# The bulk fp32r products of a two-block layer kernel read their moving operand from the last column to the first and write their bank in that order

## The chip, the cores and the metric

One NeuronCore of a Trainium2 chip. The metric is device time in microseconds of one execution of the kernel; the median of three runs is given. TensorE is called PE here, its weight loads PEld; VectorE is DVE, ScalarE ACT, GpSimd POOL, SyncE SP.

## What is computed

Two transformer-like blocks, one after the other, over 512 tokens of width 1024 in float32. Cut to the parts whose matrix products matter here:

```python
# first block
proj = einsum('bsd,de->bse', rms_norm(x), w_in)           # 1024 -> 3080
mixed = concat([gated_deltanet(...), multiscale_pool(...), short_gated_conv(...)])
x = x + einsum('bse,ed->bsd', mixed, w_out)
h = rms_norm(x, norm2_g)
x = x + (silu(h @ w_gate) * (h @ w_up)) @ w_down          # 1024 -> 2816 -> 1024
x = x + sigmoid(x @ ple_gate) * (p @ ple_proj)
x = rms_norm(x, final_g)
# second block
mix = token_mixer(rmsnorm(x), ...)                        # mLSTM heads and causal attention, then w_out
x = x + rmsnorm(mix, norm_post_mix)
x = x + rmsnorm(square(relu(rmsnorm(x) @ w_up)) @ w_down) # 1024 -> 4096 -> 1024
```

## The kernel before

Activations are held with features on the 128 partitions and the 512 tokens along the free dimension. Each large product is done on PE in the type fp32r. To keep float32 accuracy, weights and activations are split into a high part, rounded to fp32r, and a low part (the value less its high part), and three products are summed in one PSUM bank: high weight by high activation, low weight by high activation, high weight by low activation.

A plan written ahead (`plan`, lines 81 to 170) lists the weight blocks in the order of use, each of up to 128 x 1024 elements, and the output tiles that each serves, 128 output features by 512 tokens. A block is loaded by a DMA of SP (line 1925) into one of three `raw` buffers, its high part `wh` is written by ScalarE (line 2373), its low part `wl` in two halves by GpSimd (line 1953). Three buffers of `wh` and `wl` are in turn (four late in the second block). On PE the function `gemm` (line 1968) does one output tile: it waits for the low half of its block and for the reader of the bank that it is about to write, then loops over the `nk` slices of 128 input features, and for each issues the three products of lines 1995, 1996 and 1997 into the same bank. The moving operand (`mh`, `ml`: the activations, 128 x 512) is the third argument and the stationary one (a 128 x 128 piece of `wh` or `wl`) the second; each product loads its own weights. Four banks `bank` are used in turn and four `aux` for everything else. The last product of a tile raises `gemm_done`, on which ScalarE or VectorE waits before it reads the whole bank.

Variants of the same loop: `gemm_pair` (line 2026) and `gemm_triple` (line 2001) take two or three tiles slice by slice as the activations come ready, `first_pair` (line 2095) does that for the first two tiles of all, and `last_half` (line 1247) does the last tile in two halves of 256 tokens. `by_token` (line 1014) has the roles turned round: activations are stationary, and the weights move, 256 or 512 columns wide; it isn't touched by the change. Nor are the products in plain float32 (sums over partitions with a matrix of ones, attention scores and values, transposes), which PE does between the tiles. PE executes its instructions in the order written.

All operands on PE are read with a step of one element, but for one stationary operand in the function `mlstm` (lines 1096 to 1098), which repeats one column with step 0.

Of the kernel before, what the change touches and what calls it, by code (L numbers as in the profile page):

```python
# [16 lines left out]
P = 128  # L17
T = 512
D = 1024
KD = D // P  # L20
# [9 lines left out]
NBANK = 4  # L30
# [147 lines left out]
class Plan:  # L178
# [30 lines left out]
    def done(self, kind, idx):  # L209

        return self.at[kind, idx] + 1


def build(nc, ins, out):
    pl = Plan()
    with ExitStack() as ctx:
# [21 lines left out]
        ah = sb("ah", [P, KD, T], F32R)  # L238
        al = sb("al", [P, KD, T], F32R)
# [759 lines left out]
        def tensor_second(pe, gemm, gemm_pair, ssq, transpose4, mlp, state):  # L999
# [247 lines left out]
            def last_half(half, between=None):  # L1247

                _, _, b, col, nk, stride = pl.tiles[LAST]
                pe.wait_ge(wl_ready, 2 * (b + 1))  # L1250
                eng, n = pl.read[LAST - NBANK + half]
                pe.wait_ge(bank_read[eng], n)
                h, l = wh[pl.slot[b]], wl[pl.slot[b]]
                mh, ml = yh[(len(MLP2) - 1) % 2], yl[(len(MLP2) - 1) % 2]
                ps = bank[(LAST + half) % NBANK][:, 0:HALF]
                s = slice(half * HALF, (half + 1) * HALF)
                for k in range(nk):
                    c = slice(k * stride + col, k * stride + col + P)
                    nc.tensor.matmul(ps, h[:, c], mh[:, k, s], start=(k == 0), stop=False)
                    nc.tensor.matmul(ps, l[:, c], mh[:, k, s], start=False, stop=False)  # L1260
                    last = nc.tensor.matmul(ps, h[:, c], ml[:, k, s], start=False, stop=(k == nk - 1))
                    if between and k == nk - 2:
                        between()
                last.then_inc(gemm_done, 1)
# [700 lines left out]
        def _(pe):  # L1965
            state = dict(t=0)

            def gemm(kind, idx, mov=None, ready=None, order=None, part=None, into=None):

                t = state["t"]  # L1970
                k_, i_, b, col, nk, stride = pl.tiles[t]
                assert (k_, i_) == (kind, idx), (k_, i_, kind, idx)
                state["t"] += 1
                pe.wait_ge(wl_ready, 2 * b + 1)
                whole = False
                if t >= NBANK:

                    eng, n = pl.read[t - (NBANK if into is None else 1)]
                    pe.wait_ge(bank_read[eng], n)
                mh, ml = mov or (ah, al)  # L1980
                h, l = wh[pl.slot[b]], wl[pl.slot[b]]
                ps = (bank[t % NBANK] if into is None else into)[:, :]
                if part and part[0] < part[1] - 1:
                    state["t"] -= 1
                for n, k in enumerate(order or range(nk)):
                    if part and n * part[1] // nk != part[0]:
                        continue
                    if ready:

                        pe.wait_ge(ready[0], ready[1] + n + 1)  # L1990
                    c = k * stride + col
                    if c >= block_cols(b) // 2 and not whole:
                        pe.wait_ge(wl_ready, 2 * (b + 1))
                        whole = True
                    nc.tensor.matmul(ps, h[:, c:c + P], mh[:, k, :], start=(n == 0), stop=False)  # L1995
                    nc.tensor.matmul(ps, l[:, c:c + P], mh[:, k, :], start=False, stop=False)  # L1996
                    last = nc.tensor.matmul(ps, h[:, c:c + P], ml[:, k, :], start=False, stop=(n == nk - 1))  # L1997
                if not part or part[0] == part[1] - 1:
                    last.then_inc(gemm_done, 1)

            def gemm_triple(first, fill):

                t = state["t"]
                state["t"] += 3
                for u in range(3):
                    assert pl.tiles[t + u][:2] == (first[0], (first[1][0], first[1][1] + u))
                    pe.wait_ge(wl_ready, 2 * (pl.tiles[t + u][2] + 1))
                    eng, n = pl.read[t + u - NBANK]
                    pe.wait_ge(bank_read[eng], n)
                for k in range(KD):  # L2010
                    c = slice(k * P, k * P + P)
                    pe.wait_ge(ah_ready, KD * fill + k + 1)
                    for u in range(t, t + 3):
                        b = pl.tiles[u][2]
                        ps = bank[u % NBANK][:, :]
                        nc.tensor.matmul(ps, wh[pl.slot[b]][:, c], ah[:, k, :], start=(k == 0), stop=False)
                        nc.tensor.matmul(ps, wl[pl.slot[b]][:, c], ah[:, k, :], start=False, stop=False)
                    pe.wait_ge(al_ready, KD * fill + k + 1)
                    for u in range(t, t + 3):
                        b = pl.tiles[u][2]  # L2020
                        last = nc.tensor.matmul(bank[u % NBANK][:, :], wh[pl.slot[b]][:, c], al[:, k, :], start=False,
                                                stop=(k == KD - 1))
                        if k == KD - 1:
                            last.then_inc(gemm_done, 1)

            def gemm_pair(first, second, ready, order=None, between={}):
# [10 lines left out]
                for n, k in enumerate(order or range(KD)):  # L2037
                    pe.wait_ge(ready[0], ready[1] + n + 1)
                    c = slice(k * P, k * P + P)
                    for u in (t, t + 1):  # L2040
                        b = pl.tiles[u][2]
                        ps = bank[u % NBANK][:, :]
                        nc.tensor.matmul(ps, wh[pl.slot[b]][:, c], ah[:, k, :], start=(n == 0), stop=False)  # L2043
                        nc.tensor.matmul(ps, wl[pl.slot[b]][:, c], ah[:, k, :], start=False, stop=False)  # L2044
                        last = nc.tensor.matmul(ps, wh[pl.slot[b]][:, c], al[:, k, :], start=False, stop=(n == KD - 1))  # L2045
                        if n == KD - 1:
                            last.then_inc(gemm_done, 1)
                    if n in between:
                        between[n]()
# [45 lines left out]
            def first_pair():  # L2095
# [5 lines left out]
                for k, u in [(0, 0), (1, 0), (0, 1), (1, 1)] + [(k, u) for k in range(2, KD) for u in range(2)]:  # L2101
# [4 lines left out]
                    if (k, u) == (4, 0):  # L2106
                        pe.wait_ge(wl_ready, 4)
                    c = slice(k * P, k * P + P)
                    nc.tensor.matmul(bank[u][:, :], wh[u][:, c], zh[:, k, :], start=(k == 0), stop=False)
                    nc.tensor.matmul(bank[u][:, :], wh[u][:, c], zl[:, k, :], start=False, stop=False)  # L2110
                    for j in low.get(k, ()):
                        c = slice(j * P, j * P + P)
                        last = nc.tensor.matmul(bank[u][:, :], wl[u][:, c], zh[:, j, :], start=False,
                                                stop=(j == KD - 1))
                    if k == KD - 1:
                        last.then_inc(gemm_done, 1)
# [958 lines left out]
```

## Time and profile before

| | |
|---|---|
| median of three runs | 1372.46 us (1371.91 to 1372.87) |
| the profiled execution: span from first to last instruction | 1369.8 us |
| PE busy with products | 1296.2 us, 95% |
| VectorE, GpSimd, ScalarE busy | 584.7, 566.8, 507.0 us |
| mean granted clock of PE | 0.974 of full speed |
| DMA | 114.44 MB, mean 84 GB/s |

The profile gives no other time of the profiled execution than its span. A record of a product lasts from the entry of its first column to the write of its last; successive records overlap, so the time that a product costs in a stream is the distance between two starts. Float32 products that are not fp32r appear as two records each.

### The profile page before, as it was taken

To read this page: it belongs to the slowest core of one execution; us is meant where nothing else is said; L and a number is where in the kernel's file an instruction comes from. 1 tells how busy PE (TensorE), PEld (TensorE's weight loads), DVE (VectorE), ACT (ScalarE), POOL (GpSimd) and SP (SyncE) were. 2 spreads that over 40 slices of the span, in tenths; PEclk is the share of its full clock that TensorE was granted. 3 is DMA by queue.
4 is the path that set the end of the run, shared out by engine and by line. 5 is a ranking of instruction groups with operands and counts; after the bars stand their busy time and mean duration, and the time that the engine had idled before them with its cause. 6 is when DMAs were issued, how large, how long until landed. Compare 5 with 4: busy or idle time off the path is not lost.

```text
span 1369.8 us, 15424 instructions
## 1 busy us (share of the span) xinstructions
PE 1296.2 (95%) x6025; PEld 1027.9 (75%) x6025; DVE 584.7 (43%) x841; ACT 507.0 (37%) x782; POOL 566.8 (41%) x429
## 2 busy tenths in 40 slices
PE   7987599999999999999999999889989999999997
PEld 5765587688888888888887865555668888888886
DVE  4983442434114511211385345456477513314223
ACT  5573332634222211221464435545354323224132
POOL 4331244255455554454554432211236444544540
PEclk9999799999999999999999999989999999999999
DMA  6422202232333333332332231101214333333321
GB/s 170 151 62 69 70 17 77 62 108 86 106 93 92 103 98 93 95 105 77 108 95 75 78 61 46 47 18 31 76 47 123 93 99 100 93 93 104 96 62 62
DMA packets 218367, 114.44 MB, mean 84 GB/s; under 512 B 21604, under 2 KB 216368, under 8 KB 218040
## 3 DMA queue, kind: packets, MB, share of 16 engines
q1 hardware_dynamic: 217192, 110.50, 28.4%
q10 hardware_dynamic: 976, 2.90, 0.6%
q8 instruction: 48, 0.79, 0.2%
q14 instruction: 23, 0.19, 0.0%
q0 software_dynamic: 128, 0.07, 0.0%
HBM read 110.03 MB, written 2.38 MB: 82 GB/s over the span
## 4 chain that ended last, share of the span: by engine, by line
PE 77%; DVE 4%; issue 3%; ACT 3%; POOL 3%; SPq 1%; DMA 0%; DVEq 0%; ACTq 0%; POOLq 0%
PE bank L1995 21%; PE bank L1997 21%; PE bank L1996 21%; POOL wl L1953 2%; PE bank L1146 1%; PE aux L1162 1%; PE aux L1075 1%; PE aux L1995 1%; PE bank L1024 1%; PE aux L1087 1%; PE bank L2043 1%; PE bank L1026 1%; PE bank L1025 1%; PE bank L2045 1%; PE bank L2044 1%
## 5 line engine op out<-in xcount | busy, mean ns | idle before, releaser
L1953 POOL TENSOR_TENSOR wl<-raw,wh 128x512 fp32r<-128x512 f32 (+1 forms) x402 | 543.5, 1375 | 739.3 <-ACT wh L2373 739.3
L1995 PE MATMUL bank<-ah,wh 128*128 128x512 f32 x888 | 354.8, 400 | 24.8 <-POOL wl L1953 23.7
L1996 PE MATMUL bank<-ah,wl 128*128 128x512 f32 x888 | 347.7, 392 | 0.0
L1997 PE MATMUL bank<-al,wh 128*128 128x512 f32 x888 | 347.6, 391 | 0.0
L2373 ACT CAST wh<-raw 128x1024 fp32r<-128x1024 f32 (+1 forms) x201 | 208.1, 1038 | 374.9 <-PE bank L1997 362.9
L1995 PEld LDWEIGHTS bank<-ah,wh 128*128 128x128 f32 x888 | 168.0, 189 | 65.9 <-POOL wl L1953 24.7
L1997 PEld LDWEIGHTS bank<-al,wh 128*128 128x128 f32 x888 | 167.8, 189 | 35.6
L1996 PEld LDWEIGHTS bank<-ah,wl 128*128 128x128 f32 x888 | 168.0, 189 | 35.3 <-issue 1.5
L1995 PE MATMUL bank<-yh,wh 128*128 128x512 f32 x488 | 190.7, 391 | 0.1
L1997 PE MATMUL bank<-yl,wh 128*128 128x512 f32 x488 | 190.0, 389 | 0.0
L1996 PE MATMUL bank<-yh,wl 128*128 128x512 f32 x488 | 189.9, 389 | 0.0
L1997 PEld LDWEIGHTS bank<-yl,wh 128*128 128x128 f32 x488 | 91.6, 188 | 19.2
L1995 PEld LDWEIGHTS bank<-yh,wh 128*128 128x128 f32 x488 | 91.6, 188 | 19.2 <-DVE yl L2685 0.5
L1996 PEld LDWEIGHTS bank<-yh,wl 128*128 128x128 f32 x488 | 91.6, 188 | 18.8
L913 DVE TENSOR_TENSOR y<-bank,sg 128x512 f32<-128x512 f32 x22 | 15.2, 691 | 166.6 <-PE bank L1997 161.2
L1831 DVE CAST yh<-y 128x512 fp32r<-128x512 f32 x32 | 34.7, 1085 | 77.8 <-ACT y L1523 77.8
L1846 DVE TENSOR_TENSOR acc<-bank,acc 128x512 f32<-128x512 f32 x23 | 15.9, 691 | 99.3 <-PE bank L1997 99.3
L955 DVE TENSOR_TENSOR x<-bank,x 128x512 f32<-128x512 f32 x24 | 16.6, 691 | 97.7 <-PE bank L1997 97.7
L1519 ACT ACTIVATE rl<-bank 128x512 f32<-128x512 f32 x32 | 19.1, 597 | 92.5 <-PE bank L1997 90.4
L1832 DVE TENSOR_TENSOR yl<-y,yh 128x512 fp32r<-128x512 f32 x32 | 52.2, 1631 | 1.1
L844 ACT ACTIVATE sg<-bank 128x512 f32<-128x512 f32 x22 | 13.1, 597 | 95.2 <-PE bank L1997 90.4
L2693 DVE TENSOR_TENSOR rstd<-rstd,sq 128x512 f32<-128x512 f32 x28 | 32.1, 1145 | 4.9 <-ACT sq L2406 4.9
(451 smaller groups left out, 1556.5 us busy)
## 6 DMA issues: line engine op xcount, KB each, us to landing
raw<-in_w_up SPq DMA_DIRECT2D x54, 512.0 KB, 3.9
raw<-in_w_down SPq DMA_DIRECT2D x48, 512.0 KB, 3.9
raw<-in_w_in SPq DMA_DIRECT2D x39, 512.0 KB, 3.9
raw<-in_w_gate SPq DMA_DIRECT2D x22, 512.0 KB, 3.9
raw<-in_w_out SPq DMA_DIRECT2D x16, 512.0 KB, 3.6
raw<-in_ple_gate SPq DMA_DIRECT2D x8, 512.0 KB, 3.7
raw<-in_w_down SPq DMA_DIRECT2D x8, 384.0 KB, 3.3
xtok<-in_x SPq DMA_DIRECT2D x4, 512.0 KB, 5.2
```

The source lines that it names most:

```text
L913: freed(nc.vector.tensor_tensor(y, ps, sg[:, i % 3, :], ALU.mult))
L955: freed(nc.vector.tensor_tensor(x[:, m, :], ps, x[:, m, :], ALU.add))
L1519: tile("up2", (c, j), lambda ps: nc.scalar.activation(rl[:, :], ps, ACT.Relu))
L1831: link(nc.vector.tensor_copy(yh[c % 2][:, j, :], y))
L1832: nc.vector.tensor_tensor(yl[c % 2][:, j, :], y, yh[c % 2][:, j, :].bitcast(F32), ALU.subtract).then_inc(y_ready[1], 1)
L1846: freed(nc.vector.tensor_tensor(acc[:, m, :], ps, acc[:, m, :], ALU.add))
L1953: nc.gpsimd.tensor_tensor(wl[pl.slot[b]][:, half], raw[b % RAW][:, half], wh[pl.slot[b]][:, half].bitcast(F32), ALU.subtract).then_inc(wl_ ...
L1995: nc.tensor.matmul(ps, h[:, c:c + P], mh[:, k, :], start=(n == 0), stop=False)
L1996: nc.tensor.matmul(ps, l[:, c:c + P], mh[:, k, :], start=False, stop=False)
L1997: last = nc.tensor.matmul(ps, h[:, c:c + P], ml[:, k, :], start=False, stop=(n == nk - 1))
L2373: nc.scalar.copy(wh[pl.slot[b]][:, 0:w], raw[b % RAW][:, 0:w]).then_inc(wh_ready, 1)
L2693: nc.vector.tensor_tensor(rstd[:, :], rstd[:, :], sq[:, k % 2, :], ALU.add).then_inc(sum_ready, 1)
```

## The change

A function `backward` takes a two-dimensional operand and gives it with the order of its columns turned round. In `last_half`, `gemm`, `gemm_triple`, `gemm_pair` and `first_pair` each product gets both its output and its moving operand through it. The stationary operand stays as it is. Each column of the moving operand meets the same column of the bank as before, and the sums are the same sums in the same order over the slices. `by_token` and the float32 products stay forward.

```diff
--- before.py
+++ after.py
@@ -209,6 +209,11 @@
     def done(self, kind, idx):
 
         return self.at[kind, idx] + 1
+
+
+def backward(columns):
+
+    return columns[:, ::-1]
 
 
 def build(nc, ins, out):
@@ -1256,9 +1261,9 @@
                 s = slice(half * HALF, (half + 1) * HALF)
                 for k in range(nk):
                     c = slice(k * stride + col, k * stride + col + P)
-                    nc.tensor.matmul(ps, h[:, c], mh[:, k, s], start=(k == 0), stop=False)
-                    nc.tensor.matmul(ps, l[:, c], mh[:, k, s], start=False, stop=False)
-                    last = nc.tensor.matmul(ps, h[:, c], ml[:, k, s], start=False, stop=(k == nk - 1))
+                    nc.tensor.matmul(backward(ps), h[:, c], backward(mh[:, k, s]), start=(k == 0), stop=False)
+                    nc.tensor.matmul(backward(ps), l[:, c], backward(mh[:, k, s]), start=False, stop=False)
+                    last = nc.tensor.matmul(backward(ps), h[:, c], backward(ml[:, k, s]), start=False, stop=(k == nk - 1))
                     if between and k == nk - 2:
                         between()
                 last.then_inc(gemm_done, 1)
@@ -1992,9 +1997,9 @@
                     if c >= block_cols(b) // 2 and not whole:
                         pe.wait_ge(wl_ready, 2 * (b + 1))
                         whole = True
-                    nc.tensor.matmul(ps, h[:, c:c + P], mh[:, k, :], start=(n == 0), stop=False)
-                    nc.tensor.matmul(ps, l[:, c:c + P], mh[:, k, :], start=False, stop=False)
-                    last = nc.tensor.matmul(ps, h[:, c:c + P], ml[:, k, :], start=False, stop=(n == nk - 1))
+                    nc.tensor.matmul(backward(ps), h[:, c:c + P], backward(mh[:, k, :]), start=(n == 0), stop=False)
+                    nc.tensor.matmul(backward(ps), l[:, c:c + P], backward(mh[:, k, :]), start=False, stop=False)
+                    last = nc.tensor.matmul(backward(ps), h[:, c:c + P], backward(ml[:, k, :]), start=False, stop=(n == nk - 1))
                 if not part or part[0] == part[1] - 1:
                     last.then_inc(gemm_done, 1)
 
@@ -2013,12 +2018,12 @@
                     for u in range(t, t + 3):
                         b = pl.tiles[u][2]
                         ps = bank[u % NBANK][:, :]
-                        nc.tensor.matmul(ps, wh[pl.slot[b]][:, c], ah[:, k, :], start=(k == 0), stop=False)
-                        nc.tensor.matmul(ps, wl[pl.slot[b]][:, c], ah[:, k, :], start=False, stop=False)
+                        nc.tensor.matmul(backward(ps), wh[pl.slot[b]][:, c], backward(ah[:, k, :]), start=(k == 0), stop=False)
+                        nc.tensor.matmul(backward(ps), wl[pl.slot[b]][:, c], backward(ah[:, k, :]), start=False, stop=False)
                     pe.wait_ge(al_ready, KD * fill + k + 1)
                     for u in range(t, t + 3):
                         b = pl.tiles[u][2]
-                        last = nc.tensor.matmul(bank[u % NBANK][:, :], wh[pl.slot[b]][:, c], al[:, k, :], start=False,
+                        last = nc.tensor.matmul(backward(bank[u % NBANK][:, :]), wh[pl.slot[b]][:, c], backward(al[:, k, :]), start=False,
                                                 stop=(k == KD - 1))
                         if k == KD - 1:
                             last.then_inc(gemm_done, 1)
@@ -2040,9 +2045,9 @@
                     for u in (t, t + 1):
                         b = pl.tiles[u][2]
                         ps = bank[u % NBANK][:, :]
-                        nc.tensor.matmul(ps, wh[pl.slot[b]][:, c], ah[:, k, :], start=(n == 0), stop=False)
-                        nc.tensor.matmul(ps, wl[pl.slot[b]][:, c], ah[:, k, :], start=False, stop=False)
-                        last = nc.tensor.matmul(ps, wh[pl.slot[b]][:, c], al[:, k, :], start=False, stop=(n == KD - 1))
+                        nc.tensor.matmul(backward(ps), wh[pl.slot[b]][:, c], backward(ah[:, k, :]), start=(n == 0), stop=False)
+                        nc.tensor.matmul(backward(ps), wl[pl.slot[b]][:, c], backward(ah[:, k, :]), start=False, stop=False)
+                        last = nc.tensor.matmul(backward(ps), wh[pl.slot[b]][:, c], backward(al[:, k, :]), start=False, stop=(n == KD - 1))
                         if n == KD - 1:
                             last.then_inc(gemm_done, 1)
                     if n in between:
@@ -2106,11 +2111,11 @@
                     if (k, u) == (4, 0):
                         pe.wait_ge(wl_ready, 4)
                     c = slice(k * P, k * P + P)
-                    nc.tensor.matmul(bank[u][:, :], wh[u][:, c], zh[:, k, :], start=(k == 0), stop=False)
-                    nc.tensor.matmul(bank[u][:, :], wh[u][:, c], zl[:, k, :], start=False, stop=False)
+                    nc.tensor.matmul(backward(bank[u][:, :]), wh[u][:, c], backward(zh[:, k, :]), start=(k == 0), stop=False)
+                    nc.tensor.matmul(backward(bank[u][:, :]), wh[u][:, c], backward(zl[:, k, :]), start=False, stop=False)
                     for j in low.get(k, ()):
                         c = slice(j * P, j * P + P)
-                        last = nc.tensor.matmul(bank[u][:, :], wl[u][:, c], zh[:, j, :], start=False,
+                        last = nc.tensor.matmul(backward(bank[u][:, :]), wl[u][:, c], backward(zh[:, j, :]), start=False,
                                                 stop=(j == KD - 1))
                     if k == KD - 1:
                         last.then_inc(gemm_done, 1)
```

## Rows read from the trace of the kernel before

**Rows 1.** The page: span; engine totals; shares of the last chain by line.
```profile
span 1369.8 us, 15424 instructions
...
PE 1296.2 (95%) x6025; PEld 1027.9 (75%) x6025; DVE 584.7 (43%) x841; ACT 507.0 (37%) x782; POOL 566.8 (41%) x429
...
PE bank L1995 21%; PE bank L1997 21%; PE bank L1996 21%; POOL wl L1953 2%; PE bank L1146 1%; PE aux L1162 1%; PE aux L1075 1%; PE aux L1995 1%; PE bank L1024 1%; PE aux L1087 1%; PE bank L2043 1%; PE bank L1026 1%; PE bank L1025 1%; PE bank L2045 1%; PE bank L2044 1%
```

**Rows 2.** Waits of PE: waiter, releaser, us in total, times, longest.
```profile
PE bank L1995 <- POOL wl L1953: 23.7, 3, 18.3
```

**Rows 3.** Stretches: length, busy time (records) by engine, PE clock, DMA share, GB/s.
```profile
311.00:675.00 364.00, 363.83 (x1605) 300.94 (x1604) 96.74 (x126) 91.66 (x110) 184.88 (x138) 1.00 0.33 97
765.00:1000.00 235.00, 213.65 (x912) 140.31 (x910) 119.26 (x227) 106.30 (x215) 63.38 (x49) 0.95 0.19 50
```

**Rows 4.** Timeline of PE, first MLP: start us, length us, what (first, last of nineteen).
```profile
399.83 0.39 PE L1995 MATMUL bank<-ah,wh 128*128 128x512 f32 x1
...
403.91 0.39 PE L1995 MATMUL bank<-ah,wh 128*128 128x512 f32 x1
```

**Rows 5.** Timeline of PE, last tile, 256 columns (first, last of twenty-one).
```profile
1352.67 0.28 PE L1259 MATMUL bank<-yh,wh 128*128 128x256 f32 x1
...
1355.07 0.28 PE L1261 MATMUL bank<-yl,wh 128*128 128x256 f32 x1
```

**Rows 6.** Timeline of PE, triple of second MLP: line 2021 changes banks, 2016 and 2017 share.
```profile
1010.65 0.84 PE L2021 MATMUL bank<-al,wh 128*128 128x512 f32 x3
1011.33 0.39 PE L2016 MATMUL bank<-ah,wh 128*128 128x512 f32 x1
1011.55 0.39 PE L2017 MATMUL bank<-ah,wl 128*128 128x512 f32 x1
```

**Rows 7.** Groups by line and shape, PE: count, busy us, mean ns, idle before.
```profile
L1995 PE MATMUL bank<-ah,wh 128*128 128x512 f32 x888 | 354.8, 400 | 24.8 <-POOL wl L1953 23.7 <-ACT v L1327 0.7 <-DVE craw L2767 0.4
...
L1995 PE MATMUL bank<-yh,wh 128*128 128x512 f32 x488 | 190.7, 391 | 0.1
...
L2043 PE MATMUL bank<-ah,wh 128*128 128x512 f32 x48 | 20.0, 417 | 2.2 <-DVE al L2685 2.1 <-POOL wl L1953 0.2
...
L1995 PE MATMUL aux<-ah,wh 128*128 128x512 f32 x32 | 15.4, 482 | 0.0
...
L2016 PE MATMUL bank<-ah,wh 128*128 128x512 f32 x24 | 10.7, 445 | 4.5 <-ACT ah L1491 4.5
...
L2109 PE MATMUL bank<-zh,wh 128*128 128x512 f32 x16 | 8.3, 518 | 2.8 <-ACT wh L2373 2.7
L1995 PE MATMUL bank<-cqh,wh 128*128 128x512 f32 x16 | 7.8, 486 | 0.0
...
L1259 PE MATMUL bank<-yh,wh 128*128 128x256 f32 x16 | 4.8, 298 | 0.0
...
L1995 PE MATMUL bank<-ckh,wh 128*128 128x512 f32 x4 | 1.7, 420 | 0.0
```

**Rows 8.** Timeline of PE, float32 sums of ones between two tiles.
```profile
302.22 1.02 PE L2057 MATMUL aux<-rstd,ones 128*128 128x512 f32 x2
303.08 1.88 PE L2060 MATMUL aux<-sq,ones 128*128 128x512 f32 x4
```

**Rows 9.** Instructions of one line: count, ns min/median/max; lines 1097 and 1995.
```profile
L1097 PEld LDWEIGHTS aux<-r4h,identr x8: 180/181/284, 779.7 to 888.6; 4*128 4x128 f32 x8
...
L1995 PEld LDWEIGHTS bank<-ah,wh x888: 186/188/338, 43.6 to 1264.3; 128*128 128x128 f32 x178
```

**Rows 10.** Timeline of PE, where the kind of product changes: first, one between, last.
```profile
13.19 0.77 PE L2109 MATMUL bank<-zh,wh 128*128 128x512 f32 x1 [2.67 <-ACT wh L2373]
...
748.47 0.39 PE L1024 MATMUL bank<-wh,ah 128*128 128x256 f32 x1
748.70 0.28 PE L1025 MATMUL bank<-wl,ah 128*128 128x256 f32 x1
...
1359.82 0.38 PE L1280 MATMUL aux<-cst,acc 128*128 128x128 f32 x2
```

## The prediction

> **What bounds the kernel now.** I read the page first. TensorE (PE) is busy 95% of the span, and the chain of work that ended last runs 63% of the span through three lines that the change touches, 21% each [rows 1]. A busy PE is not proof of a bound, so the waits come next: the longest thing that PE waits for is the low half of a weight block, 23.7 us in three waits, 18.3 of them in one [rows 2]; that is 1.7% of the span. By stages the picture is sharper [rows 3]: in the first MLP PE is busy 363.83 of 364 us, and in the second attention stage 213.65 of 235, so in the first MLP nothing but PE's own rate sets the time, and I take the second, whose loop is the same, to be like it. What must be read, then, is the price of one bulk product, not its record length: a record lasts 0.39 us from first column to last write, but records overlap, and only the distance from start to start is paid.
>
> That distance: from 399.83 to 403.91 us eighteen products of 512 columns start, 4.08/18 = 0.2267 us each [rows 4]. For 256 columns it is (1355.07 - 1352.67)/20 = 0.1200 us [rows 5]. The difference, 0.1067 us for 256 columns, is one column per cycle at 2.4 GHz, the level granted in the first MLP (1.00) [rows 3]; so 512 columns cost 0.2133 us and each product has 0.0133 us on top that does not depend on its width. Nor does it depend on which bank is written: where three products in a row go to three different banks they take (1011.33 - 1010.65)/3 = 0.2267 us, and a pair into one bank takes 0.22 by the two digits of its rows [rows 6]. So today's surcharge is not a bank that turns round.
>
> **The change part by part.** It removes no instruction, adds none, moves none, and alters no wait or semaphore. Each changed product reads the same 512 (in the last tile's halves 256) fp32r elements per partition, starting at the last, and writes the same elements of its bank in the same reversed order. How many there are [rows 7]: groups of line 1995 sum to 888 + 488 + 32 + 16 + 16 + 16 + 4 = 1460 (of the three groups of 16 one row stands), and each stands for three products (lines 1995 to 1997), 4380; the pair, 48 x 3 = 144; the triple, 24 x 3 = 72; the first pair 16 x 3 = 48; the last halves 16 x 3 = 48. Together 4692, of which 4644 are 512 wide. At 0.2267 and 0.1200 us they hold 1052.8 + 5.8 = 1058.6 us, 77% of the span of 1369.8. So anything that a product costs or saves is multiplied by 4692 and lies almost wholly on the path: 0.2% of the time (2.7 us) is 0.58 ns per product.
>
> The column rate. No TensorE instruction of before has a negative step on the moving or the output side, so the price must be bounded from outside. Lower end: nothing, since the engine already takes a column in every cycle and a reversed read cannot bring more of them. Upper end: a stream in which a column enters only every second cycle. The fp32 products of the sums are such passes: two records take 302.22 to 303.08, 0.43 us for 512 columns at full clock [rows 8]. I take the lower end. Every two columns that follow each other are still neighbours in memory, in the moving operand and in the bank; each tile starts at an odd last column (511 or 255), so the same pairs of neighbours are read and written as today, only each pair in the other order. The one TensorE operand of this kernel whose step isn't +1 is the weight row spread with step 0: its load takes 181 ns in the median and that of line 1995, with step 1, 188 [rows 9]. That is the weight side and a load of four partitions, thin evidence, but it shows no address path that slows down as soon as the step isn't +1.
>
> The surcharge per product. It is 13.3 ns today; 0.43 - 2 x 0.2133 leaves 3.3 ns for an fp32 pass. If it came from the start of the stream, reversal could move it either way: from -10 ns (that of an fp32 pass) to +13.3 ns (a second one). I take 0, since nothing in it depends on address or bank in the rows above.
>
> Changes of direction. Products that stay forward (attention, sums, transposes, the per-token products of line 1024) lie between the changed ones; counted along the timeline, the 6025 PE records change between the two kinds 186 times, the first before the record at 13.19 us and the last before that at 1359.82. Where the kind of product changes today, the second record starts late: 748.47 to 748.70 is 0.23 us where 0.12 is usual, 0.11 us more [rows 10]. Nearly all 186 are such boundaries already and pay that today; the bound for a further one is 0 to 0.11 us each, 0 to 20.5 us. I take 0.
>
> Readers of the banks. ScalarE and VectorE wait for a count that the last product of a tile raises, and read the whole bank afterwards; which column came last changes nothing for them, nor for the splits and the DMAs behind them, since no product ends sooner or later. Sum: 0. The profiled execution has only its span, 1369.8 us; the median of the runs is 1372.46, 2.6 us around it, which the change doesn't touch. **Forecast: 1372.5 us.**
>
> The Trainium skill speaks against this change, on its page PSUM — Partial Sum Buffer, Specifications (TRN2): lines of 8 bytes, and any access pattern that isn't contiguous slows matmuls significantly. If a step of -1 counts as not contiguous, the sum would be that of the first rival below instead of 0. Its page Advanced Engine Details and Errata, Memory Cachelines, gives the reason as every two consecutive elements having to be contiguous, and a step of -1 fulfils that; by this reading the sum stays 0. No run here shows either yet.
>
> **The rivals.**
> 1. The reversed stream loses the pairing and gets a column every second cycle. Price by the fp32 pass: (0.43 - 0.2267) x 4644 + (0.215 - 0.12) x 48 = 944 + 5 = 949 us, so 2321 us, slower; it decides from 0.58 ns per product. For: nothing in the trace shows that descending addresses run at full rate. Against: the pairs stay the same neighbours. Chance 0.07. It is the first page's rule read strictly.
> 2. The rate holds, but a reversed start costs a second surcharge: 13.3 ns x 4692 = 62 us, 1435 us. For: there is a surcharge whose cause no row names. Against: it's the same in every place and with every bank. 0.05.
> 3. Direction changes cost: 186 x 0.11 = 20.5 us, 1393 us. For: the boundary rows; against: these boundaries already pay for a change of kind. 0.04.
> 4. The surcharge falls to that of an fp32 pass: 10 ns x 4692 = 47 us, 1325.5 us, faster. Against: a mirror image of the same stream has no reason to start sooner. 0.04.
> 5. The change doesn't do what it says: both sides are reversed alike, and a compiler could turn both round again. The time is then the forecast's, 1372.5; it counts into it with 0.03.
>
> **How the numbers follow.** Forecast 0.80 (with rival 5), rivals 0.07, 0.05, 0.04, 0.04. A measurement of this kernel tells about 0.2% from no change (the three runs lie within 0.07%). Of the forecast's 0.80 I give 0.78 to within 0.2% and 0.01 to either side. Faster: 0.04 + 0.01 = 0.05; same: 0.78; slower: 0.16 + 0.01 = 0.17. The range takes the forecast's 1369.7 to 1375.2 and reaches a little into the small ends of rivals 2 and 3, where the open costs lie: up to 1378, which is 1.2 ns per product or 50 direction changes at 0.11 us. Down to 1369.5. Rivals 1 and 4 and the full prices of 2 and 3 stay outside.
>
> **What the profile of the changed kernel would show.** Right: starts in the first MLP 0.2267 us apart, those of the last halves 0.1200, and between 311 and 675 us PE as full as before. Rival 1: starts 0.43 us apart there, while line 1024, which stays forward, keeps 0.12. Rival 2: both widths longer by the same number of ns. Rival 3: MLP spacing unchanged, the attention stages longer. Rival 4: spacing under 0.2267. The prediction is wrong if one product costs 0.58 ns more or less than it does now; no other step of it has a comparable multiplier.

## The result and the profile after

The changed kernel takes 1397.05 us in the median of four runs (1395.99 to 1398.37), against 1372.66 us of the kernel before beside it: a ratio of 1.0178, 95% interval 1.0163 to 1.0194. It is slower by 24.4 us, and outside the forecast range. The profiled execution took 1397.45 us, with a span of 1395.6.

The page after, with the lines that answer to [rows 1]: span, engine totals, shares of the last chain by line. Line numbers after are five higher: 1995 to 1997 of before are 2000 to 2002.

```profile
span 1395.6 us, 15424 instructions
...
PE 1320.2 (95%) x6025; PEld 1027.9 (74%) x6025; DVE 598.2 (43%) x841; ACT 506.5 (36%) x782; POOL 560.2 (40%) x429
...
PE bank L2000 21%; PE bank L2001 21%; PE bank L2002 21%; POOL wl L1958 1%; PE bank L1151 1%; PE aux L1167 1%; PE aux L1092 1%; PE aux L1080 1%; PE bank L1029 1%; PE aux L2000 1%; PE bank L1031 1%; PE bank L1030 1%; PE bank L2048 1%; PE bank L2049 1%; PE bank L2050 1%
```

There are 6025 PE records as before, the three changed lines hold 21% of the chain each as before, and PE is busy 24.0 us longer. The timeline of PE in the first MLP, first and last of sixteen starts (before: [rows 4]):

```profile
400.11 0.40 PE L2000 MATMUL bank<-ah,wh 128*128 128x512 f32 x1
...
403.61 0.40 PE L2000 MATMUL bank<-ah,wh 128*128 128x512 f32 x1
```

3.50/15 = 0.2333 us from start to start, where it was 0.2267. The last tile, 256 columns wide, first and last of thirteen starts (before: [rows 5]):

```profile
1379.51 0.28 PE L1266 MATMUL bank<-yl,wh 128*128 128x256 f32 x1
...
1380.93 0.28 PE L1266 MATMUL bank<-yl,wh 128*128 128x256 f32 x1
```

1.42/12 = 0.1183 us, where it was 0.1200. So a product of 512 columns became 6.7 ns dearer and one of 256 columns 1.7 ns cheaper. The stretch of the first MLP (before: [rows 3]) and the longest wait of PE (before: [rows 2]):

```profile
311.00:675.00 364.00, 364.00 (x1561) 293.03 (x1560) 108.12 (x122) 88.69 (x107) 174.68 (x133) 1.00 0.32 93
```

```profile
PE bank L2000 <- POOL wl L1958: 23.8, 3, 18.8
```

In the same 364 us at the same clock there are 1561 records of PE instead of 1605, and its longest wait is 18.8 us where it was 18.3.

Where the 25.8 us of the span lie is read from the first starts of lines that stand at the seams. One line's instructions, before and after (count, ns min/median/max, first to last start):

```profile
L2043 PE MATMUL bank<-ah,wh x48: 387/389/799, 253.5 to 733.2; 128*128 128x512 f32 x48
...
L2016 PE MATMUL bank<-ah,wh x24: 388/389/767, 1000.4 to 1018.4; 128*128 128x512 f32 x24
...
L1259 PE MATMUL bank<-yh,wh x16: 282/283/365, 1352.2 to 1359.4; 128*128 128x256 f32 x16
```

```profile
L2048 PE MATMUL bank<-ah,wh x48: 397/398/797, 253.8 to 746.3; 128*128 128x512 f32 x48
...
L2021 PE MATMUL bank<-ah,wh x24: 397/398/764, 1016.9 to 1034.9; 128*128 128x512 f32 x24
...
L1264 PE MATMUL bank<-yh,wh x16: 279/282/364, 1378.1 to 1385.2; 128*128 128x256 f32 x16
```

The delay is 0.3 us at the first pair of `wout`, 13.1 at the end of the pair that opens the second block, 16.5 at the second block's MLP, 25.9 at the last tile, 25.8 at its end. So it grows where bulk products run: 12.8 us up to 733, 3.4 through attention, 9.4 in the second MLP. The opening, up to 253 us, before and after, columns as in [rows 3]:

```profile
0.00:253.00 253.00, 212.75 (x1209) 171.03 (x1209) 131.99 (x237) 110.89 (x176) 89.26 (x77) 0.93 0.31 85
```

```profile
0.00:253.00 253.00, 213.04 (x1208) 170.05 (x1209) 131.94 (x236) 110.67 (x176) 88.70 (x77) 0.94 0.31 85
```

### The profile page after: what moved, and what is told of

Its sections match the earlier page's. It is cut to its first block, busy times and chain, and to the rows that moved or that the text cites. A ratio compares the mean times of both kernels' runs of the same rounds, so it can differ in the third digit from the quotient of the medians.

```text
span 1395.6 us, 15424 instructions
## 1 busy us (share of the span) xinstructions
PE 1320.2 (95%) x6025; PEld 1027.9 (74%) x6025; DVE 598.2 (43%) x841; ACT 506.5 (36%) x782; POOL 560.2 (40%) x429
## 4 chain that ended last, share of the span: by engine, by line
PE 79%; DVE 4%; issue 3%; POOL 3%; ACT 2%; SPq 1%; DMA 0%; DVEq 0%; ACTq 0%; POOLq 0%
PE bank L2000 21%; PE bank L2001 21%; PE bank L2002 21%; POOL wl L1958 1%; PE bank L1151 1%; PE aux L1167 1%; PE aux L1092 1%; PE aux L1080 1%; PE bank L1029 1%; PE aux L2000 1%; PE bank L1031 1%; PE bank L1030 1%; PE bank L2048 1%; PE bank L2049 1%; PE bank L2050 1%
## 5 line engine op out<-in xcount | busy, mean ns | idle before, releaser
L1958 POOL TENSOR_TENSOR wl<-raw,wh 128x512 fp32r<-128x512 f32 (+1 forms) x402 | 536.9, 1358 | 772.7 <-ACT wh L2378 772.7
L2000 PE MATMUL bank<-ah,wh 128*128 128x512 f32 x888 | 360.4, 406 | 23.8 <-POOL wl L1958 23.8
L2001 PE MATMUL bank<-ah,wl 128*128 128x512 f32 x888 | 353.8, 398 | 0.0
L2002 PE MATMUL bank<-al,wh 128*128 128x512 f32 x888 | 353.8, 398 | 0.0
L2002 PEld LDWEIGHTS bank<-al,wh 128*128 128x128 f32 x888 | 167.5, 189 | 40.3
L2000 PE MATMUL bank<-yh,wh 128*128 128x512 f32 x488 | 194.6, 399 | 0.0
L2001 PE MATMUL bank<-yh,wl 128*128 128x512 f32 x488 | 193.9, 397 | 0.0
L2002 PE MATMUL bank<-yl,wh 128*128 128x512 f32 x488 | 193.9, 397 | 0.0
L1837 DVE TENSOR_TENSOR yl<-y,yh 128x512 fp32r<-128x512 f32 x32 | 50.8, 1589 | 1.1
L849 ACT ACTIVATE sg<-bank 128x512 f32<-128x512 f32 x22 | 13.1, 597 | 99.0 <-PE bank L2002 93.9
L921 DVE TENSOR_TENSOR yl<-y,yh 128x512 fp32r<-128x512 f32 x22 | 39.9, 1813 | 0.8
```

The costliest lines, as they stand in the source:

```text
L921: nc.vector.tensor_tensor(yl[c % 2][:, j, :], y, yh[c % 2][:, j, :].bitcast(F32), ALU.subtract).then_inc(y_ready[0], 1)
L1837: nc.vector.tensor_tensor(yl[c % 2][:, j, :], y, yh[c % 2][:, j, :].bitcast(F32), ALU.subtract).then_inc(y_ready[1], 1)
L1958: nc.gpsimd.tensor_tensor(wl[pl.slot[b]][:, half], raw[b % RAW][:, half], wh[pl.slot[b]][:, half].bitcast(F32), ALU.subtract).then_inc(wl_ ...
L2000: nc.tensor.matmul(backward(ps), h[:, c:c + P], backward(mh[:, k, :]), start=(n == 0), stop=False)
L2001: nc.tensor.matmul(backward(ps), l[:, c:c + P], backward(mh[:, k, :]), start=False, stop=False)
L2002: last = nc.tensor.matmul(backward(ps), h[:, c:c + P], backward(ml[:, k, :]), start=False, stop=(n == nk - 1))
```

## The experiments

Three theories stood at the start. A: the backward read of the moving operand costs. B: the backward write of the bank costs. C: neither does, and traffic beside PE, or the place of the weights in memory, makes the difference. Two more, D and E, are about how the cost depends on the width; they stand in the first expectation. Later ones are named where they come up. Small tests of PE alone go with the changes to the full kernel: series of 36 products in a row, each series on a line of its own, so that one row of the timeline is one series; its spacing is the start of the next series less its own, over 36. The granted clock is 1.00 in all of them.

### PE alone, by width and side

The edit is a new kernel whose program on PE is a list of such series (`o` is the bank, `w` the weights, `m` the moving operand, `f` the flags for the first and last product of a sum):

```diff
+def ff512(o, w, m, f): return nc.tensor.matmul(o, w, m, **f)
+def bb512(o, w, m, f): return nc.tensor.matmul(backward(o), w, backward(m), **f)
+def rb512(o, w, m, f): return nc.tensor.matmul(o, w, backward(m), **f)
+def wb512(o, w, m, f): return nc.tensor.matmul(backward(o), w, m, **f)
...
+for i in range(36):
+    last = mm(bank[0][:, 0:n], wgt[:, i % 16, :], mov[:, i // 3 % 4, 0:n], ...)
```

> PE alone: series of 36 products each, one bank per series, widths 128 to 512, forward (ff), both sides backward (bb), only the moving operand backward (rb), only the bank backward (wb), alternating direction (alt), and one weight for all (one); nothing of the reference is computed. The changed kernel has starts 233.3 ns apart at 512 columns (before 226.7) and 118.3 at 256 (before 120.0), seen in the full kernel beside other engines. Theory A, the read: rb512 is 233.3 and wb512 226.7. Theory B, the write: the other way round. Theory C, other engines' traffic or the weights' place in memory make the difference: bb512 equals ff512 here. Theory D, the cost is per column: bb less ff grows evenly with the width, about 3.3 ns for each 128 columns above 256, and is negative at 128. Theory E, a fixed cost by start: bb less ff is the same at all widths, which 118.3 against 120.0 speaks against.

Timeline of PE: start, length, line, shape, count. Lines 65 to 68: forward, both backward, read backward, write backward, 512 columns. 69 and 70: forward, backward at 448. 71 to 74: the four at 384. 75, 76: forward, backward at 320. 77 to 80: the four at 256.

```profile
29.97 8.32 PE L65 MATMUL bank<-mov,wgt 128*128 128x512 f32 x36
38.13 8.57 PE L66 MATMUL bank<-mov,wgt 128*128 128x512 f32 x36
46.53 8.56 PE L67 MATMUL bank<-mov,wgt 128*128 128x512 f32 x36
54.94 8.34 PE L68 MATMUL bank<-mov,wgt 128*128 128x512 f32 x36
63.11 7.46 PE L69 MATMUL bank<-mov,wgt 128*128 128x448 f32 x36
70.40 7.60 PE L70 MATMUL bank<-mov,wgt 128*128 128x448 f32 x36
77.84 6.40 PE L71 MATMUL bank<-mov,wgt 128*128 128x384 f32 x36
84.08 6.56 PE L72 MATMUL bank<-mov,wgt 128*128 128x384 f32 x36
90.48 6.57 PE L73 MATMUL bank<-mov,wgt 128*128 128x384 f32 x36
96.88 6.41 PE L74 MATMUL bank<-mov,wgt 128*128 128x384 f32 x36
103.13 5.43 PE L75 MATMUL bank<-mov,wgt 128*128 128x320 f32 x36
108.40 5.45 PE L76 MATMUL bank<-mov,wgt 128*128 128x320 f32 x36
113.69 4.48 PE L77 MATMUL bank<-mov,wgt 128*128 128x256 f32 x36
118.00 4.43 PE L78 MATMUL bank<-mov,wgt 128*128 128x256 f32 x36
122.27 4.42 PE L79 MATMUL bank<-mov,wgt 128*128 128x256 f32 x36
126.53 4.47 PE L80 MATMUL bank<-mov,wgt 128*128 128x256 f32 x36
```

| columns | forward, ns | both backward | read backward | write backward |
|---|---|---|---|---|
| 512 | 226.7 | 233.3 | 233.6 | 226.9 |
| 448 | 202.5 | 206.7 | | |
| 384 | 173.3 | 177.8 | 177.8 | 173.6 |
| 320 | 146.4 | 146.9 | | |
| 256 | 119.7 | 118.6 | 118.3 | 119.7 |

The spacings of the full kernel appear here with no other engine at work, so the traffic of C falls. Its other half, the place of the weights, isn't tested by this, since here too both operands start at the same address modulo 256 bytes; it comes back below. The read decides and the write does nothing: A, and not B. The difference is +6.7, +4.2, +4.4, +0.6 and -1.2 ns from 512 down to 256 columns: not a fixed cost per start (E), and no even growth with the width (D). At 128 columns backward was 1.4 ns dearer (111.7 against 110.3), where D expected a gain. Alternating directions at 512 columns were no remedy (234.7 ns). With one weight tile for all 36 products, still loaded for each, it was 226.7 ns forward and 233.6 backward, so a change of tile plays no part. What makes a mirror image of a read dearer was open after this.

### Only the read, and only the write, in the full kernel

```diff
-nc.tensor.matmul(backward(ps), h[:, c:c + P], backward(mh[:, k, :]), ...)
+nc.tensor.matmul(ps, h[:, c:c + P], backward(mh[:, k, :]), ...)     # only the read
+nc.tensor.matmul(backward(ps), h[:, c:c + P], mh[:, k, :], ...)     # only the write
```

and so at each of the changed lines.

> The changed kernel with only the moving operand read backward; banks are written forward, so every bulk product lands with its tokens in reversed order and the values of the reference are not computed. Theory A (the read costs): time as the changed kernel, 1397 us, starts 233.3 ns apart in the first MLP. Theory B (the write costs): time as before, 1372.5 us, starts 226.7 ns apart. If each side has a share, in between.

> The changed kernel with only the banks written backward; the moving operand is read forward, so the tokens of each bulk product land reversed and the values of the reference are not computed. Theory A (the read costs): 1372.5 us, starts 226.7 ns apart in the first MLP. Theory B (the write costs): 1397 us, starts 233.3 ns apart.

The read alone took 1398.37 us, ratio 1.0188 (1.0167 to 1.0208); the write alone 1373.52 us, ratio 1.0005 (0.9993 to 1.0016). The first MLP, columns as in [rows 3], read alone:

```profile
311.00:675.00 364.00, 364.00 (x1561) 293.94 (x1560) 108.53 (x123) 88.96 (x108) 173.97 (x132) 1.00 0.32 93
```

and write alone:

```profile
311.00:675.00 364.00, 363.83 (x1606) 301.17 (x1605) 93.36 (x126) 91.67 (x111) 185.25 (x138) 1.00 0.33 97
```

1561 products, as in the changed kernel, and 1606, as before to within one. The whole loss is the read's.

### The place of the moving operand

The kernel before has a detail that the prediction passed over. Its memory layout is padded, before several groups of buffers, so that moving operands start at the same address as the weight buffers modulo 256 bytes (lines 262 and 313 to 315):

```python
        def in_step():
            top[0] += (offs["wh0"] - top[0]) % 256
```

That made a theory S: the surcharge depends on where the moving read is against the weight read, and a reversed read comes at other places. Against it F: only the direction counts. The test shifts the moving operand by some elements of 4 bytes against the weights, "place 0" being in step:

```diff
+k = at + i // 3 % 4 * T
+last = mm(bank[0][:, :], wgt[:, i % 16, :], mov[:, k:k + T], ...)
...
+series(24, lambda o, w, m, f: nc.tensor.matmul(o, w, m, **f))
+series(24, lambda o, w, m, f: nc.tensor.matmul(o, w, backward(m), **f))
```

> PE alone, series of 36 products of 512 columns with new weights for each; nothing of the reference is computed. Only the moving operand's place changes, by 0 to 60 elements (0 to 240 bytes) against the weights, and its direction (first forward, then backward for each place). At place 0 the two are in step modulo 256 bytes, as in the changed kernel. Theory S: the surcharge of a product is the stalls where the moving read and the weight read for the next product meet in SBUF, and so it depends on their relative place. It expects spacings that change with the place, with a period of 256 bytes at most, differently for the two directions; in particular a place where backward reads cost less than 233.3 ns, perhaps less than the 226.7 of forward reads, and none below 213.3 (512 columns at 2.4 GHz). Theory F: the surcharge is a fixed cost of starting a stream that only the direction sets: 226.7 forward and 233.3 backward at every place.

Timeline of PE; lines 62 and 63 are place 0 forward and backward, 64 and 65 place 2, 72 and 73 place 16, 74 and 75 place 20:

```profile
30.16 8.32 PE L62 MATMUL bank<-mov,wgt 128*128 128x512 f32 x36
38.31 8.57 PE L63 MATMUL bank<-mov,wgt 128*128 128x512 f32 x36
46.72 8.56 PE L64 MATMUL bank<-mov,wgt 128*128 128x512 f32 x36
55.12 8.64 PE L65 MATMUL bank<-mov,wgt 128*128 128x512 f32 x36
...
113.95 8.40 PE L72 MATMUL bank<-mov,wgt 128*128 128x512 f32 x36
122.19 8.56 PE L73 MATMUL bank<-mov,wgt 128*128 128x512 f32 x36
130.59 8.48 PE L74 MATMUL bank<-mov,wgt 128*128 128x512 f32 x36
138.91 8.56 PE L75 MATMUL bank<-mov,wgt 128*128 128x512 f32 x36
```

| place, elements | 0 | 2 | 4 | 8 | 12 | 16 | 20 | 24 | 28 | 32 | 40 | 48 | 56 | 60 |
|---|---|---|---|---|---|---|---|---|---|---|---|---|---|---|
| forward, ns | 226.4 | 233.3 | 231.9 | 233.6 | 233.3 | 228.9 | 231.1 | 233.6 | 231.1 | 233.3 | 234.2 | 233.3 | 233.1 | 233.3 |
| backward, ns | 233.6 | 235.3 | 233.3 | 233.3 | 233.3 | 233.3 | 233.3 | 233.1 | 233.3 | 233.3 | 233.3 | 233.3 | 233.3 | 236.7 |

This turns the question round. Forward reads cost 226.4 ns at place 0 and 229 to 234 everywhere else; backward reads cost 233 nearly everywhere, place 0 included. F falls. S holds in that the place counts; its hope of a good place for backward reads does not.

### The same in the full kernel

Weight buffers moved up by 64 bytes, and the moving operands kept at their old addresses modulo 256, so that no bulk product is in step; once with forward and once with backward reads:

```diff
+        top[0] += 64
         wh = [sb(f"wh{i}", [P, WB], F32R) for i in range(SPLIT)]
...
-            top[0] += (offs["wh0"] - top[0]) % 256
+            top[0] += (offs["ah"] - top[0]) % 256
...
+        top[0] += (offs["wh0"] - top[0]) % 256
         wh.append(sb("wh3", [P, WB], F32R))
```

> The kernel before, all reads forward, but the weight buffers moved up by 64 bytes and the moving operands left where they were modulo 256, so that the two are no longer in step (place 48 of the offset series). Theory S (the change lost what the step modulo 256 bytes gives to forward reads): starts 233.3 ns apart in the first MLP, time about 1397 us, as the changed kernel. Theory R (a backward read costs by itself, and the place matters only in the small test): 226.7 ns and 1372.5 us.

> The changed kernel (all bulk reads backward) with the weight buffers moved up by 64 bytes in the same way. Theory S: backward reads have no place that is better, so 233.3 ns and about 1397 us again, no difference from the changed kernel. Theory R (costs add up): 233.3 ns plus what the lost step costs, about 240 ns and 1425 us.

Forward and out of step: 1396.84 us, ratio 1.0177 (1.0150 to 1.0203). Backward and out of step: 1396.85 us, ratio 1.0185 (1.0153 to 1.0218). The first MLP of the forward one (the backward one has 1561 products there, too):

```profile
311.00:675.00 364.00, 364.00 (x1561) 293.06 (x1560) 89.13 (x123) 89.25 (x109) 177.82 (x132) 1.00 0.32 93
```

Again 1561 products. The four kernels make a square: in step and forward 1372.6, and each other corner 1396.8 to 1397.1. The costs don't add up (R falls); breaking the step takes the same 24 us from a forward kernel that the change took, and nothing more from a backward one. So at 512 columns the change did not buy a dear read; it lost a cheap one. The per-token products, whose weights move, lose their step in both of these too; they are 204 of the whole and weigh little.

### More places, and fewer weight columns

S said more: that the surcharge is stalls where the moving read meets the weight read. Then fewer weight columns should make it smaller.

```diff
+series(64, lambda o, w, m, f: nc.tensor.matmul(o, w, m, **f))
...
+series(0, lambda o, w, m, f: nc.tensor.matmul(o[0:32, :], w[:, 0:32], m, **f))
```

> PE alone, as in the offset series, at further places: 1 to 63 elements, and 64, 128 and 256 (all in step modulo 256 bytes), forward and then backward, and at place 0 with weights of 96, 64 and 32 columns instead of 128, each forward and then backward; nothing of the reference is computed. Theory S: 64, 128 and 256 give 226.7 forward and 233.3 backward, as place 0; the surcharge falls with the number of weight columns read beside the stream, 32 columns costing well under half of the 13.3 ns of 128. Theory F (the surcharge belongs to the stream itself): the same surcharge with every number of weight columns.

Places 64, 128 and 256 gave 226.7 to 226.9 ns forward and 233.3 backward, as place 0, so the step is modulo 256 bytes. Timeline for the weights of 96, 64 and 32 columns at place 0, forward and backward in turn:

```profile
206.74 8.45 PE L83 MATMUL bank<-mov,wgt 128*96 128x512 f32 x36
215.03 8.56 PE L84 MATMUL bank<-mov,wgt 128*96 128x512 f32 x36
223.43 8.44 PE L85 MATMUL bank<-mov,wgt 128*64 128x512 f32 x36
231.70 8.56 PE L86 MATMUL bank<-mov,wgt 128*64 128x512 f32 x36
240.10 8.50 PE L87 MATMUL bank<-mov,wgt 128*32 128x512 f32 x36
248.44 8.56 PE L88 MATMUL bank<-mov,wgt 128*32 128x512 f32 x36
```

Forward 230.3, 229.7, 231.7 ns, backward 233.3 each. The loads get shorter (188 ns in the mean with 128 columns, 161, 134 and 109 with these), but the surcharge over 213.3 ns doesn't fall: it is 13.3 ns with 128 columns and 16.4 to 18.4 with fewer. So this half of S is wrong: it isn't a sum of stalls, one for each weight column that meets the stream. It looks rather as if 20 ns (233.3 less 213.3) were the usual price and a forward read in step beside a full weight load were let off 6.7 of it, beside a smaller one less. That is a reading of the numbers; why it should be so is not shown.

### Together, or the weights alone

Does the place count against the weights (P), or is it the moving operand's own address (M)?

```diff
+w = shift + i % 16 * P
+last = mm(bank[0][:, 0:n], wgt[:, w:w + P], mov[:, k:k + n], ...)
...
+series(48, lambda o, w, m, f: nc.tensor.matmul(o, w, m, **f), shift=48)
+series(0, lambda o, w, m, f: nc.tensor.matmul(o, w, m, **f), shift=16)
```

> PE alone, series of 36 products; nothing of the reference is computed. First both operands are moved by the same 16, 24 or 48 elements, then the weights alone, each forward and then backward; then forward reads 256 to 448 columns wide at places 24 and 48; last a new moving slice for every product, and one slice for all. Theory P (what counts is the place of the moving operand against the weights, modulo 256 bytes): moved together 226.7 forward and 233.3 backward as at place 0; weights alone moved by 16, 24 and 48 give what the offset series gave at places 48, 40 and 16: 233.3, 234.4 and 228.9 forward, and 233.3 backward throughout. Theory M (the moving operand's own place modulo 256 bytes counts): moved together as the offset series at 16, 24 and 48: 228.9, 233.3, 233.3, and weights alone moved change nothing. If a backward read costs what any forward read out of step costs, the widths at places 24 and 48 come near those of backward reads (118.3, 146.6, 177.8, 206.6 for 256, 320, 384, 448). The slice order changes nothing by either theory.

Timeline: lines 69 and 70, both operands moved by 48, forward and backward; 71 and 72, the weights alone by 16; 78, forward at place 48, 256 columns wide; 82, the same with 384 columns; 83 and 84, 448 columns at places 24 and 48:

```profile
80.00 8.33 PE L69 MATMUL bank<-mov,wgt 128*128 128x512 f32 x36
88.17 8.57 PE L70 MATMUL bank<-mov,wgt 128*128 128x512 f32 x36
96.57 8.56 PE L71 MATMUL bank<-mov,wgt 128*128 128x512 f32 x36
104.97 8.57 PE L72 MATMUL bank<-mov,wgt 128*128 128x512 f32 x36
...
151.17 4.25 PE L78 MATMUL bank<-mov,wgt 128*128 128x256 f32 x36
155.26 5.44 PE L79 MATMUL bank<-mov,wgt 128*128 128x320 f32 x36
...
172.18 6.40 PE L82 MATMUL bank<-mov,wgt 128*128 128x384 f32 x36
178.42 7.55 PE L83 MATMUL bank<-mov,wgt 128*128 128x448 f32 x36
185.81 7.44 PE L84 MATMUL bank<-mov,wgt 128*128 128x448 f32 x36
193.09 8.35 PE L85 MATMUL bank<-mov,wgt 128*128 128x512 f32 x36
```

Moved together by 16, 24 and 48: 228.1, 228.1 and 226.9 ns forward (P expected 226.7, M 228.9, 233.3 and 233.3), 233.3 to 233.6 backward. Weights alone by 16, 24 and 48: 233.3, 234.2 and 229.4 forward, which the places 48, 40 and 16 had given. That is P, and not M: the place of the one against the other counts. The 1.4 ns left over at 16 and 24 are not explained. The order of the moving slices changed little (227.5 ns forward with a new slice for every product, 227.2 with one slice for all). The last guess, that a backward read costs what a forward read out of step costs, holds at 512 columns and not below (with the spacings of the first test beside these, ns):

| columns | forward in step | forward, place 24 | forward, place 48 | both backward, in step |
|---|---|---|---|---|
| 512 | 226.7 | 233.6 | 233.3 | 233.3 |
| 448 | 202.5 | 205.3 | 202.2 | 206.7 |
| 384 | 173.3 | 176.7 | 173.3 | 177.8 |
| 320 | 146.4 | 146.7 | 146.7 | 146.9 |
| 256 | 119.7 | 119.7 | 113.6 | 118.6 |

At 384 and 448 columns place 48 costs no more than the step, and a backward read costs more than either place. At 256 columns place 48 is cheaper than the step. So that the step is the best place is shown for products of 512 columns only, which nearly all changed ones are.

### All places

> PE alone, as in the offset series, at all places of 0 to 63 elements not yet measured forward, and all even ones not yet measured backward; nothing of the reference is computed. What is asked is whether a place beats 226.7 ns in either direction, from which a faster kernel could be made by moving the operands. Theory P, as far as it goes, has one place in step and no other: forward between 227 and 238 ns everywhere here, backward 233.3 at multiples of 8 bytes or a little more. Against it would be a place under 226 ns.

The edit only lists the places left over. Forward, the cheapest were 228.6 to 228.9 ns (places 7, 15, 27, 59), the dearest 239.4 to 239.7 (places 17, 29, 33, 49), over the 238 expected; backward 233.3 at the multiples of 4 elements and 235 to 237 at the even places between. With the earlier series all 64 places are measured forward, and none is better than 226.7 at place 0. They have an order: forward reads cost 228.6 to 231.9 ns where the place leaves 3 when divided by 4, 233.6 to 239.7 where it leaves 1, and 228.9 to 236.4 at the even places (0 left out). Of the odd places only three were measured backward: 235.3 ns at place 1, 240.0 and 239.7 at places 3 and 63, which are among the cheap ones forward.

For products of 512 columns the kernel before already has the best place. Place 48 for those of 256 columns was not tried in the full kernel; over the 48 of the last tile and the 192 per-token ones, 6.1 ns each would be 1.5 us, by estimate.

## Why the prediction was wrong

**What bounds the kernel, and the multiplier: right.** PE bounds it, most of every nanosecond that a bulk product gains or loses is paid 4692 times over, and the forecast's own test (0.58 ns per product decides) was the right one. Products of 512 columns became 6.7 ns dearer: 4644 x 6.7 = 31.1 us at most. The span grew by 25.8: 12.8 + 3.4 + 9.4 us by the seams above, and next to nothing (0.3 us) in the opening up to 253 us, where 576 products by the plan should have cost 3.8 us. PE's waits did not absorb them: by the two rows of the opening it was idle for 40.3 us before and 40.0 after. What differs is the granted clock: 0.92 before and 0.96 after in the first 43 us, 0.91 and 0.95 from 72 to 108 us. A mean clock that is 0.04 higher over these 43 and 36 us is 6.3 us less at the lower of the two levels, 1.2 and 2.4 GHz, worth some 3.2 us by estimate. In the kernel with only the read backward the clock was 0.92 and 0.91 as before, and the pair of `wout` started at 254.6 us, 1.1 later than before. So the small delay of the opening is in part the luck of one profiled execution; the rest of it was not traced.

**The step that failed: the surcharge per product, "I take 0, since nothing in it depends on address or bank in the rows above."** The rows could not show such a dependence, because the layout holds all bulk operands at one place modulo 256 bytes. The argument for 0, and that against rival 4 (a mirror image has no reason to start sooner), took the stream by itself. What counts is its place against the weights that are read beside it: 226.7 ns in step, 233.3 with the weights moved by 16 elements or with the read reversed, and the full kernel lost the same 24 us when the step was broken with all reads forward. Reversing one of the two reads is no mirror image of the pair. The bound given for this step, -10 to +13.3 ns, held the +6.7 that was measured; the value of 0 was wrong, and the range, up to 1.2 ns per product, was drawn close around it. The surcharge isn't quite independent of the width either, as the prediction took from two widths: forward and in step it is 13.0 to 13.4 ns at 256, 320, 384 and 512 columns, and 15.8 at 448. The evidence lay in the kernel's text, in three lines that pad addresses for a step of 256 bytes.

**The column rate: right on the write, and right that no column is skipped.** Backward banks cost nothing (ratio 1.0005, 0.9993 to 1.0016). The page PSUM — Partial Sum Buffer of the Trainium skill, Specifications (TRN2), with its warning on patterns that aren't contiguous, read strictly, would have made them dear; a step of -1 did not count as such here. The reading by neighbours came out right; that the neighbours are the reason was not tested. Rival 1 (2321 us) fell.

**Rival 2** came nearest: a dearer product at an unchanged rate. It had the size at twice what it was, and its mark, both widths longer by the same, is wrong: 512 columns +6.7 ns, 256 columns -1.7.

**Rival 3** fell: attention, where 95 of the 186 changes of direction lie, grew by 3.4 us and not by the 10.5 that 0.11 us each would make, and the opening, with 60 of them, by 0.3. The 492 changed products that the plan has there would make 3.3 us at 6.7 ns, but that the two agree is partly chance: the kernel with only the write backward, whose products cost what they did before, took 268.3 us between the same seams (733.1 to 1001.4), 1.1 more than before. **Rivals 4 and 5** fell with the result.

**Readers of the banks: right. The splits behind them: right for the time only.** PE's wait for the low halves stayed at 23.8 us in three waits (23.7 before). But VectorE is busy 598.2 us where it was 584.7, with the same 841 instructions, against the prediction that nothing changes for the splits. One line of the first MLP accounts for it, the low half `yl` (916 before, 921 after): its 22 instructions take 1813 ns in the mean where they took 1096, 15.8 us in all. They take 1810 with only the read backward, 941 with only the write backward, 787 forward and out of step. What slows them was not traced; no wait of PE for them came up, so it cost no time here.

## What to carry to other kernels

Before a read order or an address is changed, look in the layout for padding that keeps two operands in step: what it buys can't be seen in a profile in which nothing is out of step. A uniform surcharge in a trace says that its cause is the same everywhere, not that it has none. Where a multiplier is 4692, a price that is only bounded belongs into the range with both its ends.

## What the runs showed that was not expected

With new weights for each product at 2.4 GHz, an fp32r product of 512 columns costs 226.7 ns if the forward moving read and the weights start at the same address modulo 256 bytes, and 228 to 240 ns at the other 63 places; backward reads cost 233.3 ns (to within 0.3) at every multiple of four elements that was measured but 60 (236.7), and 235 to 240 elsewhere. Place 52 and most odd places were not measured backward. The Trainium skill's page TensorE: Matmul & The Clock Gate, Part 2 (step 1), says that the two read ports are independent and that loading the next weights takes no read bandwidth from the running matmul. These runs differ: shifting the weights alone by 16 elements raised the spacing from 226.7 to 233.3 ns, so the two reads are not indifferent to each other. No series ran without weight loads. At 256 columns the order of places is another one (113.6 ns at place 48, 119.7 in step). What in the two reads makes the place count, why the width changes the order, and why fewer weight columns didn't make it cheaper, stays open.
